# GpSimd splits the weights of the gate loop, and six smaller reorderings, in a hybrid decoder step with a PEER expert mixer

## The chip, the cores and the metric

One core of one Trainium2 chip. The time is the device time of one execution in microseconds; the median of three runs is given, and one more execution was profiled.

## The reference

One step of a decoder with one trunk layer over 592 tokens: 16 meta tokens, a prompt of 512 and 8 running sequences of 8. All in float32. Cut to what is computed (`peer` takes the most time):

```python
hn = rmsnorm(x, norm1_g)
xa, ga, q, k, v, r, gl, za, zb = split_in(hn @ w_in)
xc, conv_new = causal_conv(xa, conv_buf, conv_w, conv_b)
ha, h_new = rglru(xc, h0, rg_wa, rg_ba, rg_wx, rg_bx, rg_lam)
ya = gelu(ga) * ha
log_alpha = log_sigmoid(gl @ gla_wg + gla_bg) / 16
o, S_new = gla_scan(qh, kh, vh, gh, S0, front)        # gated linear attention, 4 heads
yb = rmsnorm(o, gla_norm_g) * silu(r)
m = sigmoid(za) * (ya @ w_pa) + sigmoid(zb) * (yb @ w_pb)
x = x + m @ w_out
x = x + peer(rmsnorm(x, norm2_g), peer_wq, peer_k1, peer_k2, peer_u, peer_v)
y = rmsnorm(x, normf_g)

def peer(h, ...):      # 8 heads, 128 x 128 = 16384 experts, each a row of u and a row of v
    q = (h @ wq).reshape(n, 8, 256)
    v1, i1 = top_k(q[..., :128] . k1, 16); v2, i2 = top_k(q[..., 128:] . k2, 16)
    sv, pos = top_k(all 256 sums v1 + v2, 16)          # 16 experts per token and head
    gate = softmax(sv)
    act = gelu(h . u[idx])
    return sum of (gate * act) * v[idx]
```

## The kernel before, in words

Channels lie on the 128 partitions, tokens along the free axis. Every weight comes as a tile of 128 x 1024 float32, numbered n = 0 to 351 in the order of use: queries, keys and values (from 0), the branches (from 16), `N_PA` = 56 and `N_PB` = 64 (the two projections), `N_OUT`, `N_WQ`, `N_U` = 96 (128 tiles of `peer_u`, the up stage), `N_D` = 224 (128 tiles of `peer_v`, the down stage). The up stage computes all 16384 expert activations of every token densely and stores them; the gates are laid out densely too, and the down stage multiplies by them. For the first 128 tokens GpSimd gathers the chosen rows in place of that.

**Splitting.** TensorE multiplies in a rounded 32-bit format, so each weight tile is split in two: `w_hi`, the rounded copy, and `w_lo`, the difference, and each operand likewise; a product is hi x hi + hi x lo + lo x hi. `product()` issues 48 matmuls per tile, 8 blocks k by 3 parts by 2 token halves. SyncE loads tiles into a ring of four `w_raw`; `w_hi` and `w_lo` are rings of two. GpSimd's `split()` (L414 w_hi, L417 w_lo) makes both for the tiles below `SHARED` = 157: it waits for the load and for tile n-2 to be done. In the gate loop and behind it ScalarE makes `w_hi` (L1018, in the down stage L1089) and VectorE `w_lo` (L1584, in the down stage L1658), while GpSimd's queue holds only the gathers of the down stage.

**Start.** VectorE makes `xg_lo` per block k (L1139); tile 0 does for each k its six matmuls and waits for `xg_lo_done`.

**Attention.** VectorE makes decay products level by level and copies finished banks out by `keep()` (a masked copy, L1230), in an order written out by hand.

**PA tiles.** The first waits for `y_lo` block by block (L1323). Behind each of the first four stand ones-matmuls of a head's squares (L638).

**Up stage.** `LOOP1` = 60 tiles run while VectorE does the top-k. Then ScalarE takes the exponential of the chosen scores (L1004), VectorE normalises, TensorE transposes the chosen indices and gates (L686), ScalarE copies them (L1008). Then the gate loop, 14 times four tiles: beside the 48 matmuls of a tile TensorE does two gate quads (L696; four tokens each, one matmul of 256 columns per token, a one-hot of the second key against a gated one-hot of the first, in two parts). For each quad VectorE makes the one-hots of both keys in one comparison (`find`, L1568, 128 x 1024) and multiplies one by the gate's two parts (`gated`, L1576, 128 x 1024); a ring of four quads lies between VectorE and TensorE. ScalarE copies the first half of the result out of PSUM, VectorE adds the other half (`add_low`, L1591). `TAIL` = 12 tiles without quads follow.

**Down stage.** 16 groups of 8 tiles, 24 matmuls of 448 columns each (L724). VectorE multiplies activations by gates (`prepare`), ScalarE and VectorE split them. At the end the squares of the final norm are taken, and x is scaled (L1681).

No queue is set by a planner: each engine runs its own list in the order written, and semaphores order the engines among one another.

Of the kernel before, what the change touches and what calls it, by code (L numbers as in the profile page):

```python
# [24 lines left out]
F32R = mybir.dt.float32r  # L25
# [39 lines left out]
LOOP1 = 60  # L65
LOOP2 = NGB // 2
TAIL = NK - LOOP1 - 4 * LOOP2
assert NGB == 2 * LOOP2 and TAIL == 12 and LOOP1 % 4 == 0
SHARED = N_U + LOOP1 + 1
VR = 4  # L70
STEPS_V = (NGRP - 2) * KT
BATCH = 16

# [47 lines left out]
def build(nc, xT, trunk, up, down, cols, masks, ident, reset, segmask, iota, wgl, wg, gates, keys, conv0, h0,  # L121
# [97 lines left out]
    hot = [at(f"hot{i}", [P, 2, QT, NK], F32R, s3 + 4096 * i) for i in range(RING)]  # L219
# [80 lines left out]
    def c_(name, k=0):  # L300
# [43 lines left out]
    gparts_done, hot_done, hotg_done, g_mm, g_hi_out = (  # L344
        sem(n) for n in ("gparts_done", "hot_done", "hotg_done", "g_mm", "g_hi_out"))
    g_stored = [sem(f"g_stored{i}") for i in range(2)]
    c_in = [sem(f"c_in{i}") for i in range(2)]
    c_raw, c_hi_done, c_lo_done = sem("c_raw"), sem("c_hi_done"), sem("c_lo_done")
# [8 lines left out]
    with blk as b:  # L357
# [96 lines left out]
        def _(pe):  # L454
# [41 lines left out]
            def queries_keys(n):  # L496

                pe.wait_ge(pair_free[n % 2], n // 2 + 1)
                product(n, n, xg_hi, xg_lo, n % 2, (lambda k: pe.wait_ge(xg_lo_done, k + 1)) if n == 0 else None,
                        every=True)  # L500

            queries_keys(0)
# [124 lines left out]
            for m in range(KT):  # L627
                n = N_PA + m
                pe.wait_ge(pair_free[n % 2], n // 2 + 1)
                product(n, n, y_hi, y_lo, n % 2, (lambda k: pe.wait_ge(ylo_done, k + 1)) if m == 0 else None)  # L630
                if m < HEADS:
                    h = m
# [47 lines left out]
            stage(N_U, LOOP1, hn2)  # L680
# [9 lines left out]
            def gate_quad(q, n):  # L690
# [4 lines left out]
                for t in range(QT):  # L695
                    last = nc.tensor.matmul(ps[:, 4 + 2 * (q % 2) + t // 2, (t % 2) * 2 * P:(t % 2 + 1) * 2 * P],  # L696
                                            hot[q][:, 1, t, :], hotg[q][:, t, :, :].rearrange("p s e -> p (s e)"),
                                            start=True, stop=True)
                last.then_inc(g_mm, 1)

            pe.wait_ge(bank_read, DCH)
# [52 lines left out]
        def _(act):  # L754
# [19 lines left out]

            def norm(r, raw, split=True):
                t0 = META if r else 0
                for k in range(KT):
# [3 lines left out]
                    elif r == 1:  # L781
                        act.wait_ge(xg_done, KT + k + 1)
                        A(h_hi[:, k, META:], xg2[:, k, :], ACT.Copy).then_inc(xg_hi_done, 1)
                    else:
                        act.wait_ge(x_head, k // 4 + 1)
                        act.wait_ge(x_dense, k + 1)
                    if r or k:
                        act.wait_ge(sq_used, KT * r + k)
                    A(sq[:, t0:], x[:, k, t0:], ACT.Square).then_inc(sq_done, 1)
# [224 lines left out]
            def weights_hi(base):  # L1014

                def of(j, i):
                    act.wait_ge(raw_in[(j + 1) % 4], i * 16 + ((base + j + 1) // 4 * 16 + 16))
                    A(w_hi[(j + 1) % 2][:, :, :], w_raw[(j + 1) % 4][:, :, :], ACT.Copy).then_inc(w_hi_done, 1)  # L1018
                return of

            gate_weights = weights_hi(N_U + LOOP1)

            def gates_out(j, i):

                gate_weights(j, i)
# [7 lines left out]
            def store_gates(j, i):  # L1033
# [5 lines left out]
                  gst[bb][:, 0:E1G, t0:t0 + 2 * QT], ACT.Copy)  # L1039
# [5 lines left out]
            act.wait_ge(w_split, SHARED)  # L1045
# [30 lines left out]

            up_tiles(i0 + LOOP2, i0 + LOOP2 + 1, weights_hi(N_D - TAIL), first_split)
            up_tiles(i0 + LOOP2 + 1, NK // 4, weights_hi(N_D - TAIL + 4))
# [682 lines left out]
```

## Time and profile before

| | |
|---|---|
| median of three runs | 2376.68 us (2376.58 to 2377.21) |
| the profiled execution's own time | 2375.34 us |
| its span in the trace | 2373.5 us |
| TensorE matmul, busy | 2286.1 us (96%) |
| VectorE, busy | 1640.1 us (69%) |
| GpSimd, busy | 916.3 us (39%) |
| ScalarE, busy | 715.0 us (30%) |
| chain that ended last | TensorE 82%, VectorE 12%, issue 3%, ScalarE 2% |

The span is what the trace covers; some 1.8 us of the execution's time lie around it. Busy time is the share of the span in which an engine works on an instruction. Engines in the profile: PE is TensorE, PEld its weight loads, DVE VectorE, ACT ScalarE, POOL GpSimd, SP SyncE. A number in brackets behind a row is the engine's idle time just before it, and what ended that. An instruction's duration runs from its start to its end; those of one engine that follow one another overlap a little, so the time from start to start is the shorter one.

### The profile page before, as it was taken

The numbers are of one execution on the slowest core, as the hardware profiler recorded it, in microseconds if no ns is written. First come the engines' busy times: TensorE is split into PE (matmuls) and PEld (weight loads), VectorE is DVE, ScalarE is ACT, GpSimd is POOL, SyncE is SP. The second block draws the span as 40 slices with busy tenths as digits, with TensorE's granted clock in tenths as the row PEclk, the third lists the DMA queues.
The fourth block names the chain that finished last, engine by engine and source line by source line (L and its number), as shares of the span: only waits on it lengthen the run. The fifth ranks groups of instructions, "written<-read, shape, count | busy, mean of one in ns | idle before, by whom it ended". The sixth has DMA issues, their size and how long they took to land.

```text
span 2373.5 us, 40432 instructions
## 1 busy us (share of the span) xinstructions
PE 2286.1 (96%) x15340; PEld 2210.5 (93%) x15340; DVE 1640.1 (69%) x2593; ACT 715.0 (30%) x957; POOL 916.3 (39%) x574
## 2 busy tenths in 40 slices
PE   7998999999999999999989999999999999999996
PEld 6898999999999999999989999999989999999996
DVE  7347222997675299999139999998337777777774
ACT  3212210673011011111124444444333333333332
POOL 4443423454654456666520000000035665555520
PEclk9999999999999999999989999999999999999998
DMA  4333447546654456663335444545389999999961
GB/s 166 113 122 104 149 152 221 153 151 219 203 179 140 142 182 204 211 203 132 131 118 185 176 175 179 181 179 183 133 279 333 321 329 329 326 333 327 342 235 69
DMA packets 318717, 475.28 MB, mean 200 GB/s; under 512 B 18464, under 2 KB 229024, under 8 KB 314800
## 3 DMA queue, kind: packets, MB, share of 16 engines
q1 hardware_dynamic: 185536, 256.47, 33.6%
q10 hardware_dynamic: 110576, 150.56, 18.3%
q0 software_dynamic: 22528, 67.19, 8.0%
q8 instruction: 51, 0.84, 0.1%
q14 instruction: 26, 0.21, 0.0%
HBM read 392.75 MB, written 148.52 MB: 228 GB/s over the span
## 4 chain that ended last, share of the span: by engine, by line
PE 82%; DVE 12%; issue 3%; ACT 2%; ACTq 1%; POOL 0%; DMA 0%; DVEq 0%; POOLq 0%
PE ps L467 49%; PE ps L724 25%; PE ps L696 2%; DVE w_lo L1584 1%; DVE hot L1568 1%; PE ps L655 1%; DVE gst L1591 1%; PE ps L551 1%; DVE ii L1354 1%; DVE xpad L1311 1%; PE ps L604 1%; PE ps L596 1%; ACT w_hi L1018 1%; DVE rstd L1373 0%; DVE h0sb L1364 0%
## 5 line engine op out<-in xcount | busy, mean ns | idle before, releaser
L467 PE MATMUL ps<-n_hi,w_hi 128*128 128x288 f32 x2048 | 440.4, 296 | 13.6 <-DVE w_lo L1584 9.1
L467 PE MATMUL ps<-n_hi,w_lo 128*128 128x288 f32 x2048 | 437.8, 294 | 0.0
L467 PE MATMUL ps<-n_lo,w_hi 128*128 128x288 f32 x2048 | 436.9, 294 | 0.0
L414 POOL TENSOR_SCALAR w_hi<-w_raw 128x1024 fp32r<-128x1024 f32 x157 | 194.4, 1238 | 593.9 <-issue 440.8
L417 POOL TENSOR_TENSOR w_lo<-w_raw,w_hi 128x1024 fp32r<-128x1024 f32 x157 | 414.3, 2639 | 13.1
L724 PE MATMUL ps<-c_hi,w_hi 128*128 128x448 f32 x1024 | 369.8, 361 | 5.6 <-DVE w_lo L1658 4.8
L724 PE MATMUL ps<-c_hi,w_lo 128*128 128x448 f32 x1024 | 372.2, 364 | 0.0
L724 PE MATMUL ps<-c_lo,w_hi 128*128 128x448 f32 x1024 | 371.8, 363 | 0.0
L431 POOL DMA_INDIRECT ag<-act_scratch,aidx x128 | 143.8, 1124 | 560.5 <-DMA act_scratch<-ast 521.8
L467 PEld LDWEIGHTS ps<-n_hi,w_hi 128*128 128x128 f32 x2048 | 326.8, 188 | 17.9 <-DVE w_lo L1584 11.9
L467 PEld LDWEIGHTS ps<-n_lo,w_hi 128*128 128x128 f32 x2048 | 329.2, 188 | 0.0
L467 PEld LDWEIGHTS ps<-n_hi,w_lo 128*128 128x128 f32 x2048 | 328.3, 188 | 0.0
L444 POOL DMA_INDIRECT vr<-v_rows,eidx x128 | 163.7, 1279 | 217.3 <-DVE yg L1638 172.3
L467 PE MATMUL ps<-h_hi,w_hi 128*128 128x288 f32 (+1 forms) x1024 | 227.5, 303 | 7.4 <-ACT ga L940 2.8
L1658 DVE TENSOR_TENSOR w_lo<-w_raw,w_hi 128x1024 fp32r<-128x1024 f32 x127 | 156.0, 1229 | 105.5 <-ACT w_hi L1089 105.2
L467 PE MATMUL ps<-h_lo,w_hi 128*128 128x288 f32 (+1 forms) x1024 | 222.1, 298 | 0.0
L467 PE MATMUL ps<-h_hi,w_lo 128*128 128x288 f32 (+1 forms) x1024 | 220.5, 297 | 0.0
L724 PEld LDWEIGHTS ps<-c_hi,w_hi 128*128 128x128 f32 x1024 | 192.0, 188 | 20.0 <-DVE w_lo L1658 5.5
L724 PEld LDWEIGHTS ps<-c_lo,w_hi 128*128 128x128 f32 x1024 | 192.6, 188 | 15.0
L724 PEld LDWEIGHTS ps<-c_hi,w_lo 128*128 128x128 f32 x1024 | 192.6, 188 | 10.2
L1089 ACT ACTIVATE w_hi<-w_raw 128x1024 fp32r<-128x1024 f32 x127 | 134.5, 1060 | 211.3 <-PE ps L724 211.3
L994 ACT ACTIVATE ast<-ps 128x576 f32<-128x576 f32 x128 | 83.6, 653 | 324.3 <-PE ps L467 324.0
(250 smaller groups left out, 3639.2 us busy)
## 6 DMA issues: line engine op xcount, KB each, us to landing
v_rows<-in_down SPq DMA_DIRECT2D x128, 512.0 KB, 5.2
w_raw<-in_up SPq DMA_DIRECT2D x128, 512.0 KB, 3.5
w_raw<-in_down SPq DMA_DIRECT2D x128, 512.0 KB, 6.7
w_raw<-in_trunk SPq DMA_DIRECT2D x96, 512.0 KB, 3.5
act_scratch<-ast ACTq DMA_DIRECT2D x128, 288.0 KB, 2.9
c_act<-act_scratch ACTq DMA_DIRECT2D x16, 1792.0 KB, 12.5
gate_scratch<-gst ACTq DMA_DIRECT2D x28, 1024.0 KB, 3.9
c_gate<-gate_scratch ACTq DMA_DIRECT2D x15, 1792.0 KB, 27.8
```

Source lines behind the costliest of these rows:

```text
L414: nc.gpsimd.tensor_scalar(w_hi[j % 2][:, :, :], w_raw[j][:, :, :], 1.0, 1.0, ALU.mult, ALU.mult).then_inc(w_hi_done, 1)
L417: nc.gpsimd.tensor_tensor(w_lo[j % 2][:, :, :], w_raw[j][:, :, :], f(w_hi[j % 2][:, :, :]), ALU.subtract).then_inc(w_split, 1)
L431: nc.gpsimd.indirect_dma_start(ag[:, s:s + 1], None, a_flat, bass.IndirectOffsetOnAxis(ap=aidx[:, s:s + 1], axis=0)).then_inc(ag_in[s // B ...
L444: nc.gpsimd.indirect_dma_start(vr[s % VR][:, :], None, v_rows, bass.IndirectOffsetOnAxis(ap=eidx[:, s:s + 1], axis=0)).then_inc(vr_in[s % ...
L467: last = nc.tensor.matmul(ps[:, 2 * p + a, 0:w], wt[:, k, :], act[:, k, t0 + a * w:t0 + (a + 1) * w], start=k == 0 and part == 0, stop=k = ...
L551: last = nc.tensor.matmul(ps[0:w, 4 + turn % 4, h * P:h * P + w], z[:, zk, c * P:c * P + w], z[:, h, c * P:c * P + w], start=True, stop=True)
L596: last = nc.tensor.matmul(ps[:, 4, g * 64 + s * DEC:g * 64 + (s + 1) * DEC], st_s[s % SB][:, h, d * P:(d + 1) * P], qk[:, h, t0:t0 + DEC], ...
L696: last = nc.tensor.matmul(ps[:, 4 + 2 * (q % 2) + t // 2, (t % 2) * 2 * P:(t % 2 + 1) * 2 * P], hot[q][:, 1, t, :], hotg[q][:, t, :, :].re ...
L724: last = nc.tensor.matmul(ps[:, d, 0:W], wt[:, k, :], c[:, k, :], start=first and k == 0 and part == 0, stop=final and k == E1G - 1 and pa ...
L994: A(halves(ast[j][:, :]), opair(j % 2), ACT.Gelu).then_inc(pair_free[j % 2], 1)
L1089: A(w_hi[(n + 1) % 2][:, :, :], w_raw[(n + 1) % 4][:, :, :], ACT.Copy).then_inc(w_hi_done, 1)
L1658: V.tensor_tensor(w_lo[(n + 1) % 2][:, :, :], w_raw[(n + 1) % 4][:, :, :], f(w_hi[(n + 1) % 2][:, :, :]), ALU.subtract).then_inc(w_split, 1)
```

## The change

1. TensorE's tile 0 does the parts with `w_hi` first, four matmuls per block as `xg_lo` comes, and then the sixteen with `w_lo`.
2. `keep()` is taken one copy earlier at attention level 7 too.
3. Tiles `N_PA` and `N_PA` + 1 both do blocks 0 to 6 first and then block 7 of each; the ones-matmuls of head h follow tile `N_PA` + h + 1.
4. `LOOP1` is 56 and `TAIL` 16. TensorE does 52 up tiles, the transposes, four more tiles, then the gate loop; ScalarE takes the exponential after 48 tiles and the copies after 52.
5. `find` and `gated` become 12 tensor-scalar instructions of 128 x 128 per quad: for each of the four tokens one comparison with a pointer to the token's key, and two comparisons with a following product (a pointer to the key, a pointer to a part of the gate). The pointers are addressed by the loop's register.
6. `SHARED` is `N_D` + 2 = 226: GpSimd's `split()` makes `w_hi` and `w_lo` of the gate loop, the tail and the first two down tiles; ScalarE and VectorE do from the third down tile on. `prepare(0)` waits for a new semaphore and runs in pairs. ScalarE's wait for its stored activations stands in front of the third load of them and no longer ahead of the first down-stage `w_hi`.
7. The last norm's squares are interleaved by block: `LAST_SQUARES`.

```diff
-LOOP1 = 60
+LOOP1 = 56
-SHARED = N_U + LOOP1 + 1
+SHARED = N_D + 2
+LAST_SQUARES = ((),) * 5 + ((0, 1), (2, 3), (4, 5, 6))
...
-            queries_keys(0)
+            pe.wait_ge(pair_free[0], 1)
+            pe.wait_ge(w_hi_done, 1)
+            for k in range(KT):
+                pe.wait_ge(xg_lo_done, k + 1)
+                for act in (xg_hi, xg_lo):
+                    for a in range(2):
+                        nc.tensor.matmul(ps[:, a, 0:H2], w_hi[0][:, k, :], act[:, k, a * H2:(a + 1) * H2],
+                                         start=k == 0 and act is xg_hi, stop=False)
+            pe.wait_ge(w_split, 1)
+            for k in range(KT):
+                for a in range(2):
+                    last = nc.tensor.matmul(ps[:, a, 0:H2], w_lo[0][:, k, :], xg_hi[:, k, a * H2:(a + 1) * H2],
+                                            start=False, stop=k == KT - 1)
+            last.then_inc(tile_done, 1)
...
+            for ks in (range(KT - 1), (KT - 1,)):
+                for n in (N_PA, N_PA + 1):
+                    if ks[0] == 0:
+                        pe.wait_ge(pair_free[n % 2], n // 2 + 1)
+                        pe.wait_ge(w_split, n + 1)
+                    last = product_part(n, y_hi, y_lo, ks)
+                    if ks[0]:
+                        last.then_inc(tile_done, 1)
...
-            stage(N_U, LOOP1, hn2)
+            stage(N_U, LOOP1 - 4, hn2)
             pe.wait_ge(sc_copied, 3 * PH + 1)
             pe.wait_ge(chosen_done, 1)
...
+            stage(N_U + LOOP1 - 4, 4, hn2)
             pe.wait_ge(bank_read, DCH)
...
-            up_tiles(0, LOOP1 // 4)
+            up_tiles(0, LOOP1 // 4 - 2)
 
             act.wait_ge(picked, 1)
             A(chosen[:, :, 2, :], chosen[:, :, 2, :], ACT.Exp).then_inc(gate_exp, 1)
+            up_tiles(LOOP1 // 4 - 2, LOOP1 // 4 - 1)
...
-                gate_weights(j, i)
...
-            for j in range(4):
-                act.wait_ge(a_stored[j], 16 * (NK // 4 + 1))
-            act.wait_ge(tile_done, N_D)
-            c_load(1, 1)
+            act.wait_ge(w_split, SHARED)
...
-                    if n + 1 < N_END:
+                    if SHARED <= n + 1 < N_END:
...
-                keep(turns_to(lv - 2) + (lv in (5, 6)))
+                keep(turns_to(lv - 2) + (lv >= 5))
...
-                V.tensor_tensor(hot[q][:, :, :, :],
-                                iot[:, :].unsqueeze(1).unsqueeze(1).to_broadcast([P, 2, QT, NK]),
-                                chT[:, 0:2, ds(n * QT, QT)].unsqueeze(3).to_broadcast([P, 2, QT, NK]),
-                                ALU.is_equal).then_inc(hot_done, 1)
...
-                V.tensor_tensor(hotg[q][:, :, :, :],
-                                f(hot[q][:, 0, :, :]).unsqueeze(2).to_broadcast([P, QT, 2, NK]),
-                                f(g_hl[:, :, ds(n * QT, QT)]).rearrange("p s t -> p t s").unsqueeze(3
-                                ).to_broadcast([P, QT, 2, NK]), ALU.mult).then_inc(hotg_done, 1)
...
+                for t in range(QT):
+                    at_ = [chT[:, s, ds(n * QT + t, 1)] for s in range(2)]
+                    V.tensor_scalar(hot[q][:, t, :], iot[:, :], at_[1], None, ALU.is_equal)
+                    for s in range(2):
+                        last = V.tensor_scalar(hotg[q][:, t, s, :], iot[:, :], at_[0],
+                                               f(g_hl[:, s, ds(n * QT + t, 1)]), ALU.is_equal, ALU.mult)
+                last.then_inc(hotg_done, 1)
...
-                    weights_lo(j + 1, i * 4 + (N_U + LOOP1 + j + 1))
...
-            for n in range(N_D - TAIL, N_D):
-                weights_lo(n + 1, n + 1)
-                k = 3 * (n - (N_D - TAIL))
-                prepare(0, range(k, min(k + 3, E1G)))
+            dve.wait_ge(cg_set, 4 * LOOP2)
+            for k in range(0, E1G, 2):
+                prepare(0, (k, k + 1))
+            dve.wait_ge(w_split, SHARED)
...
-                    if d >= 5:
-                        for k in ((0, 1, 2), (3, 4), (5, 6))[d - 5]:
-                            squares(2, k)
+                    for k in LAST_SQUARES[d]:
+                        squares(2, k)
```

## Rows read from the trace of the kernel before

**Rows 1.** The page's busy times, of the whole span: engine, us, share, instructions.

```profile
PE 2286.1 (96%) x15340; PEld 2210.5 (93%) x15340; DVE 1640.1 (69%) x2593; ACT 715.0 (30%) x957; POOL 916.3 (39%) x574
```

**Rows 2.** TensorE's waits: instruction <- what ended it, us in all, times, longest us.

```profile
PE ps L467 <- DVE xg_lo L1139: 14.8, 4, 11.4
...
PE ps L467 <- DVE w_lo L1584: 9.1, 12, 0.8
```

**Rows 3.** Windows: stretch, us, busy per engine (instructions), granted clock, DMA share, GB/s.

```profile
236.12:244.26 8.14, 8.14 (x53) 8.14 (x52) 1.88 (x15) 0.00 (x0) 0.00 (x0) 0.82 0.06 17
...
832.00:1168.00 336.00, 332.23 (x2503) 330.89 (x2504) 285.60 (x1028) 50.07 (x65) 210.73 (x103) 1.00 0.56 181
...
1228.20:1655.90 427.70, 415.11 (x3137) 411.96 (x3138) 396.71 (x393) 202.01 (x307) 0.00 (x0) 0.99 0.49 177
...
1363.45:1370.76 7.31, 7.31 (x58) 7.31 (x57) 7.05 (x7) 2.94 (x5) 0.00 (x0) 1.00 0.33 112
```

**Rows 4.** Timeline of TensorE: start, us, instructions [idle before <- releaser].

```profile
235.03 1.36 PE L551 MATMUL ps<-zed 128*80 128x80 f32 x8 [5.85 <-DVE attn L1230]
...
549.40 0.61 PE L467 MATMUL ps<-y_hi,w_hi 128*128 128x288 f32 x2 [3.28 <-DVE y_lo L1323]
...
1224.84 2.66 PE L686 MATMUL ps<-idt,chosen 128*128 128x128 f32 x12 [6.20 <-DVE chosen L1547]
...
1228.20 0.84 PE L467 MATMUL ps<-n_hi,w_hi 128*128 128x288 f32 x2 [0.70 <-ACT chT L1008]
...
1740.92 0.73 PE L724 MATMUL ps<-c_hi,w_hi 128*128 128x448 f32 x1 [2.97 <-DVE w_lo L1658]
...
2350.27 0.47 PE L724 MATMUL ps<-c_hi,w_hi 128*128 128x448 f32 x1 [1.79 <-DVE w_lo L1658]
```

**Rows 5.** Chain that ended last, around the PA tiles: start, us, what.

```profile
550.97 3.07 PE ps L638 x8
...
554.04 6.35 PE ps L467 x48
...
560.39 1.94 PE ps L638 x8
```

**Rows 6.** Timeline of VectorE in the gate loop.

```profile
1364.71 0.68 DVE L1591 TENSOR_TENSOR gst<-gst,ps 128x512 f32<-128x512 f32 x1
...
1365.31 1.22 DVE L1568 TENSOR_TENSOR hot<-iot,chT 128x1024 fp32r<-128x1024 f32 x1
...
1366.65 1.22 DVE L1576 TENSOR_TENSOR hotg<-hot,g_hl 128x1024 fp32r<-128x1024 f32 x1
...
1367.79 1.22 DVE L1584 TENSOR_TENSOR w_lo<-w_raw,w_hi 128x1024 fp32r<-128x1024 f32 x1
```

**Rows 7.** Timeline of VectorE, tensor-scalar instructions and their neighbours.

```profile
18.14 0.52 DVE L1136 TENSOR_SCALAR hn_raw<-x,col 128x592 f32<-128x592 f32 x1
...
18.57 0.76 DVE L1139 TENSOR_TENSOR xg_lo<-hn_raw,xg_hi 128x592 fp32r<-128x592 f32 x1
...
1056.60 0.23 DVE L1522 TENSOR_SCALAR ca<-ci 128x128 uint32<-128x128 uint32 x1
...
1056.75 0.22 DVE L1523 TENSOR_SCALAR ca<-ci 128x128 uint32<-128x128 uint32 x1
...
1225.25 0.29 DVE L1555 SCALAR_TENSOR_TENSOR cand<-chosen 128x128 f32<-128x128 f32 x1
```

**Rows 8.** Timeline of GpSimd and VectorE where they meet.

```profile
160.43 4.58 POOL L414 TENSOR_SCALAR w_hi<-w_raw 128x1024 fp32r<-128x1024 f32 x1 [11.40 <-issue]
...
163.70 0.41 DVE L1217 TENSOR_TENSOR zed<-zed,qk 128x256 f32<-128x256 f32 x1
...
165.10 2.40 POOL L417 TENSOR_TENSOR w_lo<-w_raw,w_hi 128x1024 fp32r<-128x1024 f32 x1
...
662.21 1.05 POOL L414 TENSOR_SCALAR w_hi<-w_raw 128x1024 fp32r<-128x1024 f32 x1 [2.45 <-issue]
...
662.85 0.73 DVE L1441 TENSOR_SCALAR xg<-x,col 128x576 f32<-128x576 f32 x1
```

More of the change, by code:

```diff
@@ L217, in build @@
     scores = at("scores", [P, CT, 16, NK], F32, s3)
-    hot = [at(f"hot{i}", [P, 2, QT, NK], F32R, s3 + 4096 * i) for i in range(RING)]
+    hot = [at(f"hot{i}", [P, QT, NK], F32R, s3 + 4096 * i) for i in range(RING)]
     hotg = [at(f"hotg{i}", [P, QT, 2, NK], F32R, s3 + (16384, 20480, 45568, 49664)[i]) for i in range(RING)]
@@ L498, in queries_keys @@
                 pe.wait_ge(pair_free[n % 2], n // 2 + 1)
-                product(n, n, xg_hi, xg_lo, n % 2, (lambda k: pe.wait_ge(xg_lo_done, k + 1)) if n == 0 else None,
-                        every=True)
-            queries_keys(0)
+                product(n, n, xg_hi, xg_lo, n % 2, every=True)
+            pe.wait_ge(pair_free[0], 1)
[12 more added lines that the diff above has]
+            last.then_inc(tile_done, 1)
             norm(0)
@@ L626, in _, with product_part @@
             pe.wait_ge(ri_done, 2 * KT)
[L627 to L632, printed above, removed]
+            def product_part(n, hi, lo, ks):
+                for k in ks:
+                    pe.wait_ge(ylo_done, k + 1)
+                    for part, (wt, act) in enumerate(((w_hi[n % 2], hi), (w_hi[n % 2], lo), (w_lo[n % 2], hi))):
+                        for a in range(2):
+                            last = nc.tensor.matmul(
+                                ps[:, 2 * (n % 2) + a, 0:HO], wt[:, k, :], act[:, k, a * HO:(a + 1) * HO],
+                                start=k == 0 and part == 0, stop=k == KT - 1 and part == 2)
+                return last
+            for ks in (range(KT - 1), (KT - 1,)):
[6 more added lines that the diff above has]
+                        last.then_inc(tile_done, 1)
+            for m in range(1, KT):
+                if m > 1:
+                    tile(N_PA + m, (y_hi, y_lo))
+                if m <= HEADS:
+                    h = m - 1
                     if h >= 2:
@@ L773, in _, with square @@
             epsc = small[:, 40:41]
+            def square(r, k):
+                t0 = META if r else 0
+                if r == 2:
+                    act.wait_ge(x_head, k // 4 + 1)
+                    act.wait_ge(x_dense, k + 1)
+                if r or k:
+                    act.wait_ge(sq_used, KT * r + k)
+                A(sq[:, t0:], x[:, k, t0:], ACT.Square).then_inc(sq_done, 1)
             def norm(r, raw, split=True):
                 t0 = META if r else 0
-                for k in range(KT):
+                for k in range(KT) if r < 2 else (7,):
                     if r == 0:
@@ L1092, in _ @@
                         act.wait_ge(c_lo_done, E1G)
+                        for j in range(4):
+                            act.wait_ge(a_stored[j], 16 * (NK // 4 + 1))
                         c_load(0, 2)
@@ L1601, in gate_pass @@
                             find(q % RING, n + RING)
-                            gated(q % RING, n + RING)
+            dve.wait_ge(gparts_done, 2)
             for q in range(RING):
                 find(q, q, wait=False)
-            dve.wait_ge(gparts_done, 2)
-            for q in range(RING):
-                gated(q, q)
-            dve.wait_ge(w_split, SHARED)
             with dve.Fori(0, LOOP2 - 1) as i:
```

43 lines of the change are left out of this document (16 added, 27 removed).

## The prediction

> **What bounds the kernel now.** I read the page's busy times first: TensorE works 96% of the span, VectorE 69%, GpSimd 39% [rows 1]. So a gain can only come out of the stretches in which TensorE stands still or runs slowly, and a loss out of making it wait where it does not wait now. The list of TensorE's waits shows that they are few and short: 14.8 us for xg_lo at the start, and 12 waits, 9.1 us in all, for VectorE's w_lo, which is the gate loop [rows 2]. The table by stretches then gives the room in each. The gate loop takes 427.7 us for 56 tiles, TensorE working 415.1 of it, VectorE 396.7, GpSimd nothing at all [rows 3]: VectorE is as full there as TensorE, so this is the stretch where changed element-wise work can show. Last, the timeline of TensorE gives the single stops that the diff touches [rows 4].
>
> **The small parts.** One of TensorE's 288-column matmuls goes by every 0.13 us: 7.31 us for a tile with its two gate quads, 48 + 8 matmuls, at a granted clock of 1.00 [rows 3].
>
> (1) Start. TensorE follows xg_lo column block by column block. Before, 6 matmuls were left after the last block; now 4, and then 16 with w_lo: 14 more by 0.134 (296 columns), +1.9 us. The wait of 11.4 us before the first matmul is for xg_lo [rows 2], which the edit doesn't touch. Bounds: 0 if the earlier matmuls, now four and not six per block, free anything, and +5 if the slow stretch at the start lasts longer.
>
> (2) Attention, level 7: VectorE takes the masked copy on which TensorE stood 5.85 us [rows 4] before the differences of level 7 and no longer behind them. The stop goes, and with it the slow tile behind it: 8.14 us at a granted clock of 0.82 [rows 3], which at full clock is 0.82 of that, 6.7. Together -7.2; the level's differences come one copy later, and what uses them is no wait in the list.
>
> (3) PA tiles: 14 matmul groups of two tiles now stand ahead of the last y_lo, which hides the stop of 3.28 us [rows 4] and keeps the next ones-matmuls at full clock, 1.94 and not 3.07 us [rows 5]. But both w buffers are now held until the two tiles end one behind the other, and the split of the third needs 3.4 us (below) behind tile 56, under 0.8 of tile 57's last part and 1.94 of ones-matmuls: a new wait of about 0.7. -3.7.
>
> (4) Transposes: TensorE stood 6.20 us for chosen and 0.70 for its copies [rows 4]. Now ScalarE takes the exponential after 48 tiles, four tiles stand between the transposes and the loop, and VectorE fills the four rings under them (four times F below, about 10 us, under 4 x 6.35 [rows 5]). -6.9.
>
> (5) First down tiles: ScalarE's w_hi waited behind its own store, TensorE 2.97 us [rows 4]. GpSimd has split both first tiles long before. -3.0.
>
> (6) End: ScalarE took all squares after its last weights; interleaved, the stop of 1.79 [rows 4] goes for the most part. -1.6.
>
> Sum of the small parts: 1.9 - 7.2 - 3.7 - 6.9 - 3.0 - 1.6 = -20.5 us; the bounds are -22.4 with the start at nothing and -6 with the start at +5 and each gain halved.
>
> **The gate loop.** VectorE now does per tile two additions, one w_lo, two finds and two products: 2 x 0.60 + 1.14 + 2 x 1.34 + 2 x 1.14, from start to start of neighbours [rows 6] (0.60 is 1364.71 to 1365.31; w_lo lasts as long as a product), 7.3 us, which just fits TensorE's 7.31. After the change w_lo goes to GpSimd, and each find with its product becomes 12 tensor-scalar instructions of 128 columns, four with one pointer, eight with two. The trace has none like these. From below: two such without a pointer start 0.15 us apart [rows 7]. With one pointer, 592 columns hold VectorE 0.43 us (18.14 to 18.57); two tensor-tensor widths (1024 columns in 1.22, 592 in 0.76 [rows 6, 7]) give 1.065 ns a column, so 592 in 0.43 are two columns a step, 0.315, and a fixed 0.115: 0.18 for 128 columns. The second pointer, taken from a register in a loop, is on no row. From above: 0.29 us, a dependent 128-column instruction in full [rows 7]. I take the 0.22 that the 128-column row lasts, since nothing then overlaps: F = 12 x 0.217 = 2.60 us a quad, bounds 1.80 and 3.48. VectorE alone would need 2 x 2.60 + 2 x 0.60 = 6.4 a tile and would fit.
>
> GpSimd's split takes 1.05 + 2.40 = 3.45 us a tile when it is alone [rows 8], and would fit too. The two don't go together, though. A tensor-scalar of VectorE at 662.85 came to lie on GpSimd's w_hi of 662.21 and ended only 0.32 after it, 0.73 where 0.52 is its length; and GpSimd's w_hi at 160.43 lasted 4.58 and not 1.05, until VectorE's row of 128x256 instructions was over [rows 8]. So each waits for the other's whole instruction, and GpSimd gets no turn inside a row of instructions that follow one another. VectorE's additions read PSUM and leave the way open: two per tile, and GpSimd has two instructions per tile. Each of these starts under an addition (0.60 of 1.05 and of 2.40), and the find behind it waits for its end. The tile is then two finds and one split, 2 x 2.60 + 3.45 = 8.65 us, against 7.31 of TensorE. The w buffers are two, so GpSimd can't work ahead more than a tile, and the lead of four quads on VectorE's side runs out in the first tiles. 56 x 8.65 = 484.4, against 427.7 [rows 3]: +56.7. TensorE then stops about 1.3 us a tile, a stop after which rows show no slow matmul yet (0.47 after 1.79, but 0.73 after 2.97 [rows 4]).
>
> The Trainium skill ("SBUF — State Buffer", the section on SBUF's two separate sides) says that GpSimd and VectorE share one pair of ports as an exclusive lock, taken by a VectorE instruction in its two-port mode or with two SBUF inputs, and that the other blocks for the whole instruction. By that rule the tile would be no shorter than the sum of the finds and the split. The trace agrees with 0.73 against 0.52 and 4.58 against 1.05.
>
> In the tail (16 tiles) and the two first down tiles a split of 3.45 us has 6.35 of TensorE's to hide under [rows 5, 8], and VectorE has no finds left; there the sharing costs 0, or up to 3.45 once where VectorE's first products of the down stage fall on a split.
>
> **Sum.** -20.5 + 56.7 = +36.2. The profiled execution took 2375.34 us (span 2373.5 and 1.84 around it), so 2411.5 for such a one; it lies 1.3 below the median of the runs, 2376.68, from which +36.2 gives 2412.9. A tile of 8.00 us would balance everything: (427.7 + 20.5) / 56. That is F = 2.28, or 0.19 an instruction.
>
> **The rivals.** A is the above: by its own bounds for the instruction (0.197 to 0.237) tiles of 8.2 to 9.1 us, 2388 to 2440.
>
> B, the other side: sharing doesn't bind, and GpSimd's split disappears beside short VectorE instructions. The place is the gate loop, the price 0 in place of +56.7, and it decides from F = 1.93 (2 x 1.93 + 3.45 = 7.31) or if instructions of 128 columns with a pointer don't hold the way. For it speaks the lower row of 0.15 (F = 1.80) and the top-k stretch, where VectorE works 285.6 and GpSimd 210.7 of 336 us and TensorE still 332 [rows 3]. Against it: most of VectorE's work there is searches of one operand. Also if these instructions run one column a step (0.136 + 0.115, F = 3.0) and lock nothing, VectorE needs 7.2 and fits. The loop is 56 x 7.31 = 409, -18.4; with the small parts -38.9: 2337.8.
>
> The Trainium skill ("VectorE: DVE Perf Modes", the section on the TRN2 errata) gives 58 cycles and half the columns for an instruction from SBUF to SBUF; an estimate from that page is 0.127 us, F = 1.5, and the tile 6.5, which would be rival B. The rows disagree with it in part: without a pointer I see 0.15.
>
> C: nothing overlaps, GpSimd's start falls beside the additions and not under them, or the pointers cost 0.27 each: 2 x 2.60 + 1.2 + 3.45 = 9.85 a tile, 551.6 for the loop, +123.9 - 20.5: 2480.1.
>
> D: it lands between, a tile of 7.7 to 8.1: the loop gives back what the small parts win, 2360 to 2382. (That the edits don't do what they say would be this too: the loop as now, and the six stops only halved.)
>
> **How the numbers follow.** A 0.50, B 0.24, D 0.16, C 0.10. The number is A's, 2412. Its own range is 2388 to 2440. The whole range runs from just under B, 2336, to 2455, half-way towards C; it leaves out C and B's faster edge, and reaches two thirds of the way from A to C. 0.2% (4.8 us) is about what a measurement of this kernel can tell from no change: faster is B and 0.07 of D, 0.31; within it the rest of D, 0.09; slower A and C, 0.60.
>
> **What would show it.** A: in the loop GpSimd's w_hi and w_lo last longer than 1.05 and 2.40 or VectorE's first tensor-scalar of a row does, TensorE stops for GpSimd's w_lo about 1.3 us a tile, and the loop is near 484. B: no such stops, and 409. The start of one tensor-scalar to the next settles F: 0.217, 0.15 or 0.25. The six stops of [rows 2, 4] should be gone, each by itself; a stop left there takes its term out of the -20.5. Wrong would make it above all a pointer that costs nothing, an order of turns on the ports that lets GpSimd in between short instructions, or pointers from registers whose working out takes longer than the instruction.

## The result, and the profile after

The changed kernel takes 2453.23 us (2451.09 to 2454.07, four runs) against 2376.63 us: a ratio of 1.0323, 95% interval 1.031 to 1.0336, so 76.6 us more. The direction was forecast and the time lies just inside the whole range (2336 to 2455), but beyond rival A's own (2388 to 2440), and what came is more than twice the forecast of +36.2. The span is 2452.3 us, 78.8 more than the span before; the sums below are made on spans.

The page's busy times, to set against [rows 1]: VectorE and GpSimd have gained 141 and 243 us, TensorE 20.

```profile
PE 2305.8 (94%) x15340; PEld 2209.7 (90%) x15340; DVE 1781.2 (73%) x3644; ACT 606.9 (25%) x858; POOL 1159.3 (47%) x712
```

TensorE's list of waits, to set against [rows 2] and the stops of [rows 4]: instruction <- what ended it, us in all, times, longest.

```profile
PE ps L728 <- DVE gst L1613: 84.8, 106, 1.5
PE ps L509 <- DVE xg_lo L1172: 16.5, 6, 11.3
PE ps L469 <- POOL w_lo L419: 4.8, 6, 1.1
...
PE ps L469 <- DVE mix L1422: 3.1, 1, 3.1
...
PE ps L757 <- DVE w_lo L1675: 2.8, 1, 2.8
PE ps L487 <- DVE rstd L1155: 2.5, 1, 2.5
```

One wait has come that outweighs all others: 84.8 us in 106 stops in which the gate quad (L728) waits for VectorE's addition (L1613), which frees the bank. It is not the wait for GpSimd's w_lo that the prediction named; that one is 4.8 us in all, none of it in the gate loop. The stops of 5.85 us for attn, 3.28 for the first y_lo and 6.20 for chosen are gone, but 3.1 for mix and 2.8 for a down tile's w_lo are new.

The window of the gate loop, with the columns of [rows 3]:

```profile
1190.40:1711.45 521.05, 436.21 (x3140) 411.50 (x3139) 512.11 (x1408) 110.53 (x223) 192.79 (x112) 1.00 0.40 146
```

521.05 us and not 427.7, VectorE busy for 512.1 of it, the clock at full. One tile of it, as VectorE, GpSimd and the gate quads show it in the timeline (start, us, instructions, idle before):

```profile
1409.41 0.74 PE L728 MATMUL ps<-hotg,hot 128*128 128x256 f32 x4 [1.20 <-DVE gst L1613]
...
1411.41 0.27 DVE L1603 TENSOR_SCALAR hot<-iot,chT 128x128 fp32r<-128x128 f32 x1
1411.61 1.44 DVE L1605 TENSOR_SCALAR hotg<-iot,chT,g_hl 128x128 fp32r<-128x128 f32 x2
...
1411.92 1.05 POOL L416 TENSOR_SCALAR w_hi<-w_raw 128x1024 fp32r<-128x1024 f32 x1 [5.89 <-issue]
...
1412.96 0.67 DVE L1613 TENSOR_TENSOR gst<-gst,ps 128x512 f32<-128x512 f32 x1
1413.06 2.39 POOL L419 TENSOR_TENSOR w_lo<-w_raw,w_hi 128x1024 fp32r<-128x1024 f32 x1
1413.56 1.97 DVE L1603 TENSOR_SCALAR hot<-iot,chT 128x128 fp32r<-128x128 f32 x1
...
1415.45 0.59 DVE L1605 TENSOR_SCALAR hotg<-iot,chT,g_hl 128x128 fp32r<-128x128 f32 x2
1415.97 0.28 DVE L1603 TENSOR_SCALAR hot<-iot,chT 128x128 fp32r<-128x128 f32 x1
1416.16 0.60 DVE L1605 TENSOR_SCALAR hotg<-iot,chT,g_hl 128x128 fp32r<-128x128 f32 x2
1416.67 0.28 DVE L1603 TENSOR_SCALAR hot<-iot,chT 128x128 fp32r<-128x128 f32 x1
...
1418.09 0.68 DVE L1613 TENSOR_TENSOR gst<-gst,ps 128x512 f32<-128x512 f32 x1
...
1418.83 0.74 PE L728 MATMUL ps<-hotg,hot 128*128 128x256 f32 x4 [1.23 <-DVE gst L1613]
```

Three things are to be seen. A token's three instructions take 0.705 us (1415.97 to 1416.67): 0.195 for the comparison, 0.255 for each product, so F, a quad's 12 instructions, is 2.82. GpSimd's w_hi at 1411.92 comes in between two of these short instructions: the pair that it meets lasts 1.44 and not 0.59, VectorE loses 0.85. And GpSimd's w_lo at 1413.06 falls on the addition, which runs on beside it; the comparison behind it lasts 1.97 and not 0.28, VectorE loses 1.69. Per tile VectorE works 2 x 2.82 + 2 x 0.60 = 6.84 and loses about 2.57: 9.41, which is the distance from one of these stops to the next (1409.41 to 1418.83).

### The profile page after: what moved, and what is told of

It is laid out like the page before. It is cut to its first block, busy times and chain, and to the rows that moved or that the text cites. A ratio compares the mean times of both kernels' runs of the same rounds, so it can differ in the third digit from the quotient of the medians.

```text
span 2452.3 us, 42551 instructions
## 1 busy us (share of the span) xinstructions
PE 2305.8 (94%) x15340; PEld 2209.7 (90%) x15340; DVE 1781.2 (73%) x3644; ACT 606.9 (25%) x858; POOL 1159.3 (47%) x712
## 4 chain that ended last, share of the span: by engine, by line
PE 66%; DVE 22%; issue 9%; ACT 1%; DMA 1%; DVEq 1%; ACTq 0%; POOL 0%; POOLq 0%
PE ps L469 36%; PE ps L757 24%; DVE hotg L1605 6%; DVE hot L1603 6%; DVE gst L1613 1%; PE ps L687 1%; DVE ii L1387 1%; DVE xpad L1344 1%; PE ps L618 1%; DMA sr<-sig_scratch 1%; PE ps L610 1%; PE ps L565 1%; DVE rstd L1406 0%; DVE rstd L1429 0%; DVE zed L1239 0%
## 5 line engine op out<-in xcount | busy, mean ns | idle before, releaser
L416 POOL TENSOR_SCALAR w_hi<-w_raw 128x1024 fp32r<-128x1024 f32 x226 | 267.5, 1184 | 952.4 <-issue 710.1
L419 POOL TENSOR_TENSOR w_lo<-w_raw,w_hi 128x1024 fp32r<-128x1024 f32 x226 | 577.8, 2557 | 18.8
L1605 DVE TENSOR_SCALAR hotg<-iot,chT,g_hl 128x128 fp32r<-128x128 f32 x896 | 323.8, 401 | 0.0
L1603 DVE TENSOR_SCALAR hot<-iot,chT 128x128 fp32r<-128x128 f32 x448 | 213.7, 477 | 0.0
```

The costliest lines, as they stand in the source:

```text
L416: nc.gpsimd.tensor_scalar(w_hi[j % 2][:, :, :], w_raw[j][:, :, :], 1.0, 1.0, ALU.mult, ALU.mult).then_inc(w_hi_done, 1)
L419: nc.gpsimd.tensor_tensor(w_lo[j % 2][:, :, :], w_raw[j][:, :, :], f(w_hi[j % 2][:, :, :]), ALU.subtract).then_inc(w_split, 1)
L1603: V.tensor_scalar(hot[q][:, t, :], iot[:, :], at_[1], None, ALU.is_equal)
L1605: last = V.tensor_scalar(hotg[q][:, t, s, :], iot[:, :], at_[0], f(g_hl[:, s, ds(n * QT + t, 1)]), ALU.is_equal, ALU.mult)
```

## The experiments

The length of the gate loop below is from ScalarE's store of the last tile ahead of the loop to that of the loop's last tile; the kernel before has 427.7 by [rows 3]. The mean per tile takes in a first and a last round of four tiles that are shorter in most of the runs: in the changed kernel the first takes 33.1 us, the last 36.2 and each of the twelve between 37.65, which is 9.41 a tile.

| kernel | gate loop, us | per tile | time, us |
|---|---|---|---|
| changed kernel | 521.1 | 9.30 | 2453.2 |
| ScalarE w_hi, VectorE w_lo | 446.5 | 7.97 | 2373.4 |
| GpSimd 8 of 1024 columns | 407.1 | 7.27 | 2338.8 |
| ScalarE w_hi, GpSimd w_lo | 502.0 | 8.96 | 2432.9 |
| GpSimd in turns | 512.2 | 9.15 | 2442.1 |
| tensor-tensor find, GpSimd split | 477.7 | 8.53 | 2407.9 |
| parts 2, 4 and 7, old loop | 408.2 | 7.29 | 2330.4 |
| part 4 alone | 408.3 | 7.29 | 2344.9 |
| second pointer left out | 476.2 | 8.50 | 2407.9 |

**ScalarE and VectorE split in the gate loop and the tail.**

```diff
-SHARED = N_D + 2
+SHARED = N_U + LOOP1 + 1
...
+                gate_weights(j, i)
...
+                    weights_lo(j + 1, i * 4 + (N_U + LOOP1 + j + 1))
```

> The changed kernel, but ScalarE makes w_hi and VectorE w_lo in the gate loop and the tail, as before. Theory A (GpSimd and VectorE hold each other up: of the 9.41 us a tile in the changed loop VectorE's own work is 2 x 2.82 + 2 x 0.60 = 6.84 and 2.57 are waits for GpSimd's two instructions): the waits go, w_lo's 1.14 comes to VectorE, 7.98 a tile; the loop is 56 x 7.98 = 447 and not 521, the time 2453 - 74 = 2379. Rival B (GpSimd has no part in it; the chain from a gate quad over ScalarE's copy and VectorE's addition back to TensorE has become longer with 12 instructions per quad): the period stays near 9.4 or grows by w_lo, 2453 or more.

2373.44 us (ratio to before 0.9991, 0.9982 to 1.0001). The loop is 446.5, as theory A says to a microsecond; B falls. All the rest of the change together is worth nothing measurable in this form, and GpSimd's splitting costs 80 us on top of it.

**GpSimd's split cut to 8 columns in the gate loop.**

```diff
+                nc.gpsimd.tensor_scalar(w_hi[j % 2][:, :, 0:1], w_raw[j][:, :, 0:1], 1.0, 1.0, ALU.mult, ALU.mult
+                                        ).then_inc(w_hi_done, 1)
...
+                nc.gpsimd.tensor_tensor(w_lo[j % 2][:, :, 0:1], w_raw[j][:, :, 0:1], f(w_hi[j % 2][:, :, 0:1]),
+                                        ALU.subtract).then_inc(w_split, 1)
```

> The changed kernel, but in the 56 gate-loop tiles GpSimd splits only 8 of a tile's 1024 columns: the rest of the weights is left out, so the output is not the reference's. All waits stay. Theory A: VectorE needs 6.84 a tile, less than TensorE's 7.31, which becomes the bound: loop about 409, time 2453 - 112 = 2341, TensorE's wait for the addition gone. Rival B: the period stays 9.4 and the time near 2453, with the same wait for the addition.

2338.82 us (0.9846, 0.983 to 0.9863), 7.27 a tile. The waits for the addition are gone from the list, with the same 12 instructions, the same chain over ScalarE and the same semaphores. This settles that GpSimd's time on the data is the cause.

**ScalarE w_hi, GpSimd w_lo.**

```diff
+            with pool.Fori(G0, G0 + LOOP2) as i:
+                for j in range(1, 5):
+                    low(j % 4, i * 4 + j)
...
+                gate_weights(j, i)
```

> The changed kernel, but ScalarE makes w_hi in the gate loop and GpSimd w_lo alone. Theory A: the 0.87 us that VectorE loses to w_hi go, the 1.70 that it loses to w_lo stay: 8.54 a tile, 56 x 0.87 = 49 less, 2404. Rival A2 (what is lost is one turn, whichever instruction takes it, as a stop between two engines that share): the loss is that of w_lo in full, 2.4 a tile, and little changes, near 2445. Rival B: 2453.

2432.88 us (1.024, 1.0223 to 1.0257): 20 us less than the changed kernel and not 49, so nearer to rival A2's 2445 than to A's 2404. Timeline of this run:

```profile
1400.76 0.59 DVE L1633 TENSOR_SCALAR hotg<-iot,chT,g_hl 128x128 fp32r<-128x128 f32 x2
1401.27 0.28 DVE L1631 TENSOR_SCALAR hot<-iot,chT 128x128 fp32r<-128x128 f32 x1
1401.45 2.44 POOL L428 TENSOR_TENSOR w_lo<-w_raw,w_hi 128x1024 fp32r<-128x1024 f32 x1 [6.15 <-ACT w_hi L1074]
1401.46 2.77 DVE L1633 TENSOR_SCALAR hotg<-iot,chT,g_hl 128x128 fp32r<-128x128 f32 x2
```

With w_hi gone, w_lo starts when ScalarE is done, here inside a row of short instructions and under no addition: the pair lasts 2.77 and not 0.59, a loss of 2.18 where it was 1.69. So theory A holds with a correction that its number lacked: what is lost is the length of GpSimd's instruction less what happens to be covered by an addition. TensorE's wait for the addition is gone from the loop here; it waits for w_lo in its place, 68.6 us in 46 tiles, while VectorE is busy for 492 of 500 us (1192 to 1692).

**GpSimd in turns with the additions.**

```diff
+                if turn is not None:
+                    pool.wait_ge(hotg_done, turn)
...
+                if turn is not None:
+                    pool.wait_ge(hotg_done, turn + 1)
```

> The changed kernel, but in 13 of the 14 rounds of the gate loop GpSimd waits so that w_hi begins with one of VectorE's additions and w_lo with the next, as the prediction supposed that they do by themselves. If the prediction's rule of turns holds (0.60 of each lies under an addition), VectorE loses 0.45 + 1.79 = 2.24 a tile and not 2.57: 9.08 a tile, 52 x 0.33 = 17 less, 2436. If the loss is set by GpSimd's lengths whatever the turn, 2453.

2442.09 us (1.0281, 1.0264 to 1.0298), 11 less than the changed kernel; the loop 9 less, 9.15 a tile. GpSimd now starts under both additions, for w_hi here:

```profile
1397.42 0.67 DVE L1626 TENSOR_TENSOR gst<-gst,ps 128x512 f32<-128x512 f32 x1
1397.69 1.05 POOL L418 TENSOR_SCALAR w_hi<-w_raw 128x1024 fp32r<-128x1024 f32 x1 [2.92 <-DVE hotg L1618]
1398.02 0.80 DVE L1616 TENSOR_SCALAR hot<-iot,chT 128x128 fp32r<-128x128 f32 x1
```

The start after the semaphore comes 0.17 to 0.28 us behind the addition's, so that less than 0.60 is covered: 0.52 is lost to w_hi and 1.77 to w_lo (2.05 and not 0.28). A middle tile takes 9.16 us, near the 2 x 2.82 + 3.45 = 9.09 of the prediction's rule with the measured F. The middle rounds gain 12 us in all and the first one 2, but the last round takes 41.3 us and not 36.2, with a stop of TensorE of 4.1, and gives 5 back. So the rule of turns that the prediction took for granted holds when it is enforced; it does not come by itself.

**The old find and gated, GpSimd splitting.**

```diff
-                for t in range(QT):
-                    at_ = [chT[:, s, ds(n * QT + t, 1)] for s in range(2)]
...
+                V.tensor_tensor(hot[q][:, :, :, :],
...
+                V.tensor_tensor(hotg[q][:, :, :, :],
...
```

> The changed kernel with GpSimd splitting, but find and gated as before: one tensor-tensor of 128x1024 each per quad in place of 12 tensor-scalars. VectorE's own work is 2 x (1.34 + 1.14 + 0.60) = 6.16 a tile and not 6.84. Theory A (sharing with GpSimd, whichever form VectorE's instruction has, since these two have two SBUF inputs): 2.2 to 2.6 us lost a tile as in the runs before, 8.4 to 8.75 a tile, 36 to 56 less than the changed kernel, 2397 to 2417. Rival D (only the tensor-scalars, at two columns a step, hold GpSimd off): TensorE becomes the bound at 7.31, loop 409, 2341.

2407.86 us (1.0137, 1.012 to 1.0154), 8.62 a tile in the middle rounds: VectorE's own 6.16 and 2.46 lost. This run's rival D (not the prediction's D) falls: the tensor-tensor instructions, which read two operands from SBUF, meet GpSimd as the tensor-scalars do. Its timeline shows both sides waiting:

```profile
1401.52 1.06 POOL L416 TENSOR_SCALAR w_hi<-w_raw 128x1024 fp32r<-128x1024 f32 x1 [4.24 <-issue]
1401.95 1.69 DVE L1601 TENSOR_TENSOR hot<-iot,chT 128x1024 fp32r<-128x1024 f32 x1
1402.66 3.25 POOL L419 TENSOR_TENSOR w_lo<-w_raw,w_hi 128x1024 fp32r<-128x1024 f32 x1
1403.87 3.12 DVE L1609 TENSOR_TENSOR hotg<-hot,g_hl 128x1024 fp32r<-128x1024 f32 x1 [0.23 <-DVE hot L1601]
```

The comparison lasts 1.69 and not 1.22, until w_hi is done; then w_lo lasts 3.25 and not 2.39, until the comparison is done; then the product lasts 3.12, until w_lo is done. The run also shows that the 12 short instructions are the dearer form, 2.82 us a quad against 2.48 by [rows 6].

**Small parts with the old loop.** The kernel before with parts 2, 4 and 7 and the reordered loads at the first down tiles; start, PA tiles and the loop's instructions as before.

```diff
-    stage(N_U, LOOP1, hn2)
+    stage(N_U, LOOP1 - 4, hn2)
...
-                keep(turns_to(lv - 2) + (lv in (5, 6)))
+                keep(turns_to(lv - 2) + (lv >= 5))
...
+                    for k in LAST_SQUARES[d]:
+                        squares(2, k)
```

> The kernel before with parts 2, 4 and 7 of the change and the first down tiles as in the run with ScalarE and VectorE splitting; start, PA tiles and the gate loop (tensor-tensor find and gated, ScalarE w_hi, VectorE w_lo) as before. If the small parts add up as the trace of the changed kernel shows them (level 7 -7.9, transposes about -8, first down tiles -3, end -1.8) and the old loop keeps its 427.7: 2376 - 21 = 2355. Rival: the old loop loses what the cover tiles win, since VectorE has less of a lead: 2365 or more.

2330.43 us (0.9809, 0.9792 to 0.9825): 25 us better than the better expectation. With it four kernels stand side by side: 2330.4 with the old find and the old split, 2373.4 with the 12 short instructions alone, 2407.9 with GpSimd's split alone, 2453.2 with both. So the short instructions cost some 43 to 45 us and the split some 77 to 80, whichever form the other has (the first kernel differs besides in the start and the PA tiles, 2.5 and 1.2 us in the trace of the changed kernel). The window of its gate loop:

```profile
1185.65:1593.90 408.25, 408.25 (x3140) 408.23 (x3139) 385.71 (x384) 166.41 (x279) 0.00 (x0) 1.00 0.51 187
```

TensorE never stops in it, with the very instructions that took 427.7 before. Among what is missing are ScalarE's table loads: in the groups of the old loop (line, instruction, count, busy, mean ns, idle before) there stand

```profile
L1018 ACT ACT_TABLE_LOAD x14 | 18.0, 1283 | 8.9 <-issue 8.9
L994 ACT ACT_TABLE_LOAD x14 | 18.0, 1283 | 2.4 <-PE ps L467 2.1
```

and in the new loop no table load at all. The trace of the kernel before shows what these cost, and that they are not all of the 19.5 us:

```profile
1228.20:1242.65 14.45, 10.94 (x57) 10.61 (x57) 14.01 (x14) 3.82 (x5) 0.00 (x0) 0.62 0.50 164
...
1234.95 1.22 PE L696 MATMUL ps<-hotg,hot 128*128 128x256 f32 x4 [3.50 <-DVE hotg L1576]
...
1327.86 1.28 ACT L1018 ACT_TABLE_LOAD   x1 [0.66 <-issue]
1329.16 1.06 ACT L1018 ACTIVATE w_hi<-w_raw 128x1024 fp32r<-128x1024 f32 x1
1330.25 1.23 DVE L1584 TENSOR_TENSOR w_lo<-w_raw,w_hi 128x1024 fp32r<-128x1024 f32 x1 [0.95 <-ACT w_hi L1018]
1331.53 0.55 PE L467 MATMUL ps<-n_hi,w_hi 128*128 128x288 f32 x2 [0.80 <-DVE w_lo L1584]
```

From the third round on the load at each round's start holds up w_hi, w_lo comes late and TensorE stops. Twelve tiles of the old loop, each the one behind such a stop, take 7.8 to 8.3 us and not 7.29: 11 us in all. Another 7.2 us belong to its first tile, which takes 14.45: TensorE has just stood still for the transposes, the granted clock is 0.62 on the mean of this tile (1.2 GHz in its first 9 us), and it waits 3.50 us for VectorE, which has to fill the four rings first.

**The new PA order in place of the old one, in that kernel.**

```diff
+            for ks in (range(KT - 1), (KT - 1,)):
+                for n in (N_PA, N_PA + 1):
...
+                    last = product_part(n, y_hi, y_lo, ks)
```

> As the run with parts 2, 4 and 7 alone, with the change's order of the PA tiles besides. If the trace of the changed kernel is read rightly (the stop of 3.28 goes, but 1.07 for GpSimd's split and 3.07 for VectorE's mix come): 1.2 more than that run, 2356. By the prediction's term: 3.7 less, 2351.

2330.61 us (0.9809, 0.9792 to 0.9825) against 2330.43 without it. Neither the -3.7 of the prediction nor a loss is in the time; 1.2 us, which is what the trace says, is below what these runs tell apart.

**w_hi made one place earlier, in that kernel.**

```diff
+                        if weights:
+                            weights(j, i - i0)
...
-                gate_weights(j, i)
...
-            up_tiles(i0, i0 + LOOP2, gates_out, store_gates)
+            up_tiles(i0, i0 + LOOP2, gates_out, store_gates, gate_weights)
```

`gate_weights` moves from the start of a tile's work to its end, where it makes w_hi of tile n + 2.

> As the run with parts 2, 4 and 7 alone, but ScalarE makes w_hi of the tile after next at the end of each tile's work and no longer of the next one at its beginning, so that no table load stands ahead of it at the start of each round. If that table load is what makes w_lo late there (12 waits of TensorE, 9.1 us), the gate loop goes from 427.7 to about 417 and the time to 2344. If VectorE's 7.3 us a tile bounds the loop by themselves, nothing changes: 2355.

2329.85 us (0.9807, 0.9791 to 0.9823), the same as without it. The first expectation fails: the table loads had already gone with part 4, and there was nothing left to win.

**The kernel before with part 4 alone.**

```diff
-LOOP1 = 60
+LOOP1 = 56
...
-            stage(N_U, LOOP1, hn2)
+            stage(N_U, LOOP1 - 4, hn2)
...
+            stage(N_U + LOOP1 - 4, 4, hn2)
...
-            up_tiles(0, LOOP1 // 4)
+            up_tiles(0, LOOP1 // 4 - 2)
...
+            up_tiles(LOOP1 // 4 - 2, LOOP1 // 4 - 1)
...
+            up_tiles(LOOP1 // 4 - 1, LOOP1 // 4)
             act.wait_ge(w_split, SHARED)
```

> The kernel before with part 4 alone (4 cover tiles, the exponential after 48 tiles), 16 tail tiles; nothing else changed. If four Gelu tiles between the exponential and the loop also do away with the 28 table loads of the gate loop (the trace of the run with parts 2, 4 and 7 has none there) and these were what kept the old loop at 427.7 and not at TensorE's 408: -8 for the transposes and -19.5 for the loop, 2348. If it was another part that made the loop fast: -8 alone, 2367.

2344.87 us (0.9867, 0.985 to 0.9883). The loop's stretch has TensorE working without a break, and the table loads of the up stage are 13 in all (those of its first loop and one more):

```profile
1186.00:1600.00 414.00, 414.00 (x3182) 413.93 (x3181) 384.42 (x383) 166.51 (x279) 5.24 (x3) 1.00 0.51 186
```

```profile
L995 ACT ACT_TABLE_LOAD x13 | 16.7, 1283 | 167.7 <-PE ps L467 167.7
```

These few lines are worth 31 us: some 8 are the transposes', 19 the loop's, and 3.8 lie behind the up stage (636.8 us from the last up tile's store to the end, against 640.6 before).

**The second load at the down stage issued earlier, in the changed kernel.**

```diff
+            act.wait_ge(tile_done, N_D)
+            c_load(1, 1)
             act.wait_ge(w_split, SHARED)
...
-                    if n == N_D:
-                        c_load(1, 1)
```

> The changed kernel, but ScalarE issues the second load of activations and gates as soon as the last up tile is done, before it waits for GpSimd's splits of the first two down tiles. Theory: in the changed kernel the first issue is 2.3 us later against the second and third, the third then holds ScalarE 5.85 + 3.48 us, w_hi comes late and TensorE stops 2.85 us some 46 us into the down stage. With the earlier issue the stop is gone: 2450. Rival: the loads are held up by the chip's traffic whenever they start, and the stop stays: 2453.

2447.06 us (1.0304, 1.0287 to 1.0321). The stop of 2.85 is gone from the list, and the stretch from the last up tile's store to the end of the span falls from 638.4 to 632.5. Of these 5.9 the trace of the changed kernel shows 2.85 as the stop and some 2.4 as the 14 slower matmuls behind it, 0.373 apart and not 0.20. ScalarE's DMA issues, in the changed kernel and then in this one:

```profile
1848.25 5.85 ACTq L1078 DMA_DIRECT2D c_act<-act_scratch  x1
1854.13 3.48 ACTq L1090 DMA_DIRECT2D c_gate<-gate_scratch  x1
```

```profile
1846.35 0.37 ACTq L1078 DMA_DIRECT2D c_act<-act_scratch  x1
1846.75 5.34 ACTq L1090 DMA_DIRECT2D c_gate<-gate_scratch  x1
```

The issues hold ScalarE's queue, w_hi with it. They are slow in this run too, 5.34 us for the third c_gate, but TensorE has no stop behind 5.7 us of them as it had behind 9.3. So the stop goes with the earlier load, as the theory had it, though the loads stay slow, as the rival had it.

**The second pointer left out.**

```diff
-                                               f(g_hl[:, s, ds(n * QT + t, 1)]), ALU.is_equal, ALU.mult)
+                                               1.0, ALU.is_equal, ALU.mult)
```

> The changed kernel, but the product takes the constant 1 in place of the pointer to the gate: the gates are left out, so the output is not the reference's. If the second pointer is what makes a product 0.255 us from start to start against 0.195 for the comparison, the product comes to 0.195, F to 2.34 and the tile to 9.41 - 2 x 8 x 0.06 = 8.45: 54 less, 2399. If the second operation costs it, whatever its operand, nothing changes: 2453.

2407.89 us (1.0136, 1.012 to 1.0153), 45 less where 54 were expected. Two products and the next comparison now come in 0.59 from comparison to comparison (0.705 before):

```profile
1404.45 0.28 DVE L1603 TENSOR_SCALAR hot<-iot,chT 128x128 fp32r<-128x128 f32 x1
1404.64 0.47 DVE L1605 TENSOR_SCALAR hotg<-iot,chT 128x128 fp32r<-128x128 f32 x2
1405.04 0.28 DVE L1603 TENSOR_SCALAR hot<-iot,chT 128x128 fp32r<-128x128 f32 x1
```

So the second pointer costs 0.055 to 0.06 us an instruction; the second operation, which stays, costs nothing that shows. Most of the other 9 us went to GpSimd's turns: in a tile of 8.59 us VectorE's own work is 5.92 and 2.67 are lost, since w_lo here falls on two products (2.62 and not 0.47) and not on an addition.

**Pointers at fixed addresses.**

```diff
-                    at_ = [chT[:, s, ds(n * QT + t, 1)] for s in range(2)]
+                    at_ = [chT[:, s, q * QT + t:q * QT + t + 1] for s in range(2)]
...
-                                               f(g_hl[:, s, ds(n * QT + t, 1)]), ALU.is_equal, ALU.mult)
+                                               f(g_hl[:, s, q * QT + t:q * QT + t + 1]), ALU.is_equal, ALU.mult)
```

> The changed kernel, but all pointers stand at fixed addresses and not at those of the loop's register: keys and gates of the wrong tokens are taken, so the output is not the reference's. If the working out of the address holds an instruction up, F falls under 2.82 and the time by 112 us for each us of F. If not (the prediction feared it, the starts at 0.195 and 0.255 don't show it): 2453.

2452.36 us, against 2453.23: the working out of addresses from the loop's register costs nothing that these runs can tell.

## Why the prediction was wrong

**What bounds the kernel**: right. The gate loop decides, through VectorE, and the rest moves by a few microseconds. Not right was that VectorE is as full as TensorE in the old loop: without the table loads and the slow first tile it works 385.7 of 408.25 us there and TensorE never stops.

**The step that failed** is the gate loop's "8.65 us" a tile, the term on which the +56.7 rests; it came to 9.41. That the two engines hold each other up was right. Two parts of the term were off: an instruction's length, and the turns in which the engines take the way.

First F. The 0.217 us taken for an instruction was that of a row without a pointer. Measured are 0.195 with one pointer and 0.255 with two, F 2.82 and not 2.60: 0.44 a tile. The run with one pointer shows that the second costs this. The value estimated for one pointer from 592 columns, 0.18, was near; the second pointer stood on no row, and the bounds (0.15 and 0.29) held both.

Second, "each of these starts under an addition". w_lo does, w_hi does not: the prediction held that GpSimd gets no turn inside a row of VectorE instructions, since w_hi had lasted 4.58 behind one in [rows 8]. In the changed loop it starts between two tensor-scalars as soon as its semaphore is there, so that 0.85 of its 1.05 is lost and not 0.45, while w_lo loses 1.69 and not 1.79: 0.3 a tile in sum. Enforcing the turns takes 11 us off the time, less than the 17 that the full rule would give; without that run's long last round it would be 16.

Together they make the 0.76 between 8.65 and 9.41, 42.6 over the loop; the first round, which starts with VectorE's four quads ready, and the last, which has no quads left to make, give 6 back (4.6 and 1.5 us). That is the 36.6 us between the forecast +56.7 and the measured 521.05 - 427.7 = +93.35.

**Which wait would show it**: half right. GpSimd's own instructions are not longer, 1.05 and 2.39 on the mean of the loop's 56, and TensorE doesn't wait for w_lo. VectorE is the one that is held (its first comparison behind the addition lasts 1.97, which the prediction named as the other sign), and TensorE meets it at the bank that the addition frees. The place of a wait says who is late, and not what made it late: only the two lengthened rows of VectorE's timeline name GpSimd.

**The rule of the Trainium skill** ("SBUF — State Buffer", the section on SBUF's two separate sides), an exclusive lock held for the whole instruction, agrees with these runs: 0.85 and 1.69 lost in the changed kernel, 2.18 where w_lo falls on no addition, 2.46 a tile with tensor-tensor instructions of two SBUF inputs. The additions, with one input in PSUM, run on beside GpSimd (0.67 at 1412.96); the prediction had taken this for granted, and none of its rows shows it.

**Rivals**: B needed F under 1.93, or instructions that lock nothing; F is 2.82, and the lengthened rows exclude the other. The estimate from the Trainium skill ("VectorE: DVE Perf Modes", the section on the TRN2 errata), 0.127, is too low by 0.07 with one pointer and by 0.13 with two. C, at 9.85 a tile, was nearer to 9.41 than A: one of its conditions, a start beside the additions, came for w_hi, and a product's 0.255 is near its 0.27. D's 7.7 to 8.1 lies below.

**The small parts**: -14.4 on spans and not -20.5. Start +2.5 (forecast +1.9). Level 7 -7.9 (-7.2): the slow tile is gone, and of the stop of 5.85 us two of 1.12 and 0.35 are left. PA +1.2 in the trace (-3.7): the new wait for GpSimd was 1.07 (0.7 forecast), and the order of VectorE's list, which the step didn't follow past TensorE, puts two y_lo ahead of mix, which take 2.26 us since GpSimd's w_hi (1.55 at 588.94) holds the second up: 3.07 of stop. Transposes -8.1 (-6.9), from 9.56 us between the stages to 1.47. The down stage from its first tile to the end -2.1 (-4.6): the stop at the first tiles went, but a later one of 2.85 came, which the earlier load takes away.

**What the sum lacked**: part 4 takes 19.5 us out of the gate loop (427.7 to 408.2), 7.2 at its first tile and 11 behind its table loads. Step (4) counted only the stop ahead of the loop, and rival B's -18.4 for the loop was put down to the changed instructions, where the old ones reach 408.2 too. In the changed kernel this gain can't be seen by itself, since VectorE is the bound there: against 408.2 its loop has lost 113 us and not 93. It also helps the run with ScalarE and VectorE splitting to stay level with before in spite of 12 dearer instructions per quad. That the loads go because the functions at the loop's entry and at its end are now the same (Gelu at both, before that the exponential at the entry) is argued from the code and the counts of the runs, not tried by itself; part 4 alone shows that the loads and the slow first tile go with it, both at once.

## What to carry to other kernels

Before work is moved to an idle engine, look whether the busy engine shares something with it: GpSimd had 100% of this stretch free, and its 3.45 us a tile became 2.57 us of VectorE's, more than the 1.14 that it took off. Price short instructions per operand as well as per column; 12 small ones replaced two large ones and were dearer by 0.34 us a quad. And look at what a reordering does at a loop's entry, to the table that is loaded, the lead and the clock: four moved tiles were worth more than all the other edits, 2344.9 with them alone and 2330.4 with the small parts that help, against 2376 before.

## What was not expected of the hardware

A second pointer operand costs VectorE 0.055 to 0.06 us on an instruction of 128 columns (0.255 against 0.195), and a pointer's address from a register nothing that shows (2452.4 us with fixed addresses against 2453.2). GpSimd's instruction gets in between two tensor-scalars of VectorE that follow one another without a gap, though in the kernel before it lasted 4.58 us behind a row of tensor-tensors. In the run with the old find it goes ahead of a tensor-tensor that itself waits 0.23 us for a semaphore (3.25 us for w_lo, with the wait). Why the cases differ was not tried. DMA issues on ScalarE's queue took 5.85 and 3.48 us in place of 0.4 and 0.6 when three pairs of loads followed one another at 12 and 20 us. Two table loads of 1.28 us stood in each of the old loop's 14 rounds, and none in the same loop behind four more up tiles.
